# A merged stage of Fourier products and attention maxima: padded rows, doubled head dimension, another interleave

### Which function is being tuned?

```python
# 8 query heads, 2 key heads, head dimension 64, 16 meta tokens + 2048 tokens
def gqa_block(q_blk, k, v):
    s = jnp.einsum('bkgqd,bksd->bkgqs', q_blk, k).astype(jnp.float32) * (HEAD_DIM ** -0.5)
    p = jax.nn.softmax(s, axis=-1)
    return jnp.einsum('bkgqs,bksd->bkgqd', p.astype(v.dtype), v)
...
f_out = fourier_branch(f_in, w_fmix[i], b_fmix[i]) * jax.nn.silu(f_gate)
a_out = attention_branch(q, k, v, q_norm_g[i], k_norm_g[i], cos, sin, n_tok) * jax.nn.silu(a_gate)
```

### What does the change do?

The row tiles of the Fourier job are 128 rows high instead of 115 (there are still nine; the last has 9 rows instead of 113, and the rest of it is set to zero so that all nine products take 128 rows). Queries and keys are loaded twice, into partitions 0 to 63 and 64 to 127, so that a score matmul takes 128 rows and gives twice the score; the maxima are then scaled by -0.5. The Fourier steps begin after unit 24 instead of 12, and the pattern over four units is 1, 1, 1, 2 steps instead of 0, 2, 0, 3. The loads are put in another order: the key heads have a semaphore each, the query heads come later and between the folds, and the second chunk's tables wait for the folds.

```diff
--- before.py
+++ after.py
@@ -467,13 +467,12 @@
 
 
     JT = LF // P + 1
-    JR = -(-(LF + 1) // JT)
-    LAST = LF + 1 - (JT - 1) * JR
+    LAST = LF + 1 - (JT - 1) * P
     GP = FW // P
     SUB = [(0, P), (P, P), (2 * P, KC - 2 * P)]
     UW = 1024
     UNITS = NQ * NT * (S // UW)
-    BEGIN = 12
+    BEGIN = 24
     AFTER_T0, AFTER_T1, AFTER_OUT = 1, 3, 3
     PIECES = 3
 
@@ -484,7 +483,7 @@
         return 2 + c * chunk + 2 * JT * GP + AFTER_T0 + AFTER_T1 + (s + 1) * PIECES
 
     def steps_after(u):
-        return 0 if u < BEGIN or u % 2 == 0 else 3 if u % 4 == 3 else 2
+        return 0 if u < BEGIN else 2 if u % 4 == 3 else 1
 
     def unit_of(n):
 
@@ -512,8 +511,8 @@
         osb = st.sb("osb", [P, 2, FW])
         lo = st.sb("lo", [P, 2, FW])
         hi = st.sb("hi", [P, 2, FW])
-        qb = st.sb("qb", [HD, NQ, S], BF16)
-        kb = st.sb("kb", [HD, NKV, L], BF16)
+        qb = st.sb("qb", [2 * HD, NQ, S], BF16)
+        kb = st.sb("kb", [2 * HD, NKV, L], BF16)
         mx = st.sb("mx", [P, NQ * NT, 3])
         neg = st.sb("neg", [P, NQ * NT])
         negT = st.sb("negT", [NQ * NT, P])
@@ -538,7 +537,7 @@
         o_ready = st.sem("o_ready")
         out_ready = st.sem("out_ready")
         stored = [st.sem(f"stored{k}") for k in range(2)]
-        k_loaded = st.sem("k_loaded")
+        k_loaded = [st.sem(f"k_loaded{g}") for g in range(NKV)]
         q_loaded = [st.sem(f"q_loaded{h}") for h in range(NQ)]
         u_done = st.sem("u_done")
         m_done = st.sem("m_done")
@@ -557,13 +556,13 @@
                 def tables(c):
                     for t, table in enumerate(("dft_cos", "dft_sin")):
                         at = slice(c * KC, (c + 1) * KC)
-                        whole = (JT - 1) * JR
-                        sp.dma_start(tab[0:JR, c % 2, t, 0:JT - 1], d[table][0:whole, at].rearrange("(j p) k -> p j k", p=JR)).then_inc(t_loaded[c], 16)
+                        whole = (JT - 1) * P
+                        sp.dma_start(tab[:, c % 2, t, 0:JT - 1], d[table][0:whole, at].rearrange("(j p) k -> p j k", p=P)).then_inc(t_loaded[c], 16)
                         sp.dma_start(tab[0:LAST, c % 2, t, JT - 1], d[table][whole:whole + LAST, at]).then_inc(t_loaded[c], 16)
 
                 for j in range(JT):
-                    n = JR if j < JT - 1 else LAST
-                    sp.dma_start(f[0:n, j], d["fin"][j * JR:j * JR + n]).then_inc(f_loaded[j], 16)
+                    n = P if j < JT - 1 else LAST
+                    sp.dma_start(f[0:n, j], d["fin"][j * P:j * P + n]).then_inc(f_loaded[j], 16)
                 sp.wait_ge(set_done, 1)
                 sp.dma_start(cdsd[:], d["cdsd"]).then_inc(c_loaded, 16)
                 for c in range(GP):
@@ -573,6 +572,7 @@
                 sp.dma_start(bias[:], d["b_fmix"].rearrange("a g c -> a (g c)")).then_inc(c_loaded, 16)
                 sp.dma_start(ident[:], d["ident"]).then_inc(c_loaded, 16)
                 tables(0)
+                sp.wait_ge(folded, 2 * JT)
                 tables(1)
                 for n in range(NC * len(SUB)):
                     c, (s0, w) = n // len(SUB), SUB[n % len(SUB)]
@@ -591,26 +591,37 @@
 
             @block.gpsimd
             def _(pool):
-                pool.dma_start(kb[:], d["hT"][NQ * HD:NH * HD].rearrange("(g c) s -> c g s", c=HD)).then_inc(k_loaded, 16)
-                for h in range(2):
-                    pool.dma_start(qb[:, h], d["hT"][h * HD:(h + 1) * HD, 0:S]).then_inc(q_loaded[h], 16)
+                def load_q(h):
+
+                    for a in range(2):
+                        pool.dma_start(qb[a * HD:(a + 1) * HD, h], d["hT"][h * HD:(h + 1) * HD, 0:S]).then_inc(q_loaded[h], 16)
+
+                for g in range(NKV):
+                    for a in range(2):
+                        pool.dma_start(kb[a * HD:(a + 1) * HD, g], d["hT"][(NQ + g) * HD:(NQ + g + 1) * HD]).then_inc(k_loaded[g], 16)
+                    if g == 0:
+                        load_q(0)
                 pool.wait_ge(i_loaded, 32)
+                pool.wait_ge(set_done, 1)
                 for j in range(JT):
-                    n = JR if j < JT - 1 else LAST
+                    n = P if j < JT - 1 else LAST
                     pool.indirect_dma_start(o[0:n, j], None, d["fin"],
                                             bass.IndirectOffsetOnAxis(back_in[0:n, j:j + 1], 0)).then_inc(r_loaded[j], 16)
-                for h in range(2, NQ):
-                    pool.dma_start(qb[:, h], d["hT"][h * HD:(h + 1) * HD, 0:S]).then_inc(q_loaded[h], 16)
+                load_q(1)
                 pool.wait_ge(r_loaded[0], 16)
                 nc.gpsimd.memset(o[0:1, 0], 0.0).then_inc(r_set, 1)
                 pool.wait_ge(r_set, 1)
                 for j in range(JT):
-                    n = JR if j < JT - 1 else LAST
+                    n = P if j < JT - 1 else LAST
                     pool.wait_ge(f_loaded[j], 16)
                     pool.wait_ge(r_loaded[j], 16)
                     nc.gpsimd.tensor_tensor(e[0:n, j], f[0:n, j], o[0:n, j], ALU.add).then_inc(folded, 1)
                     pool.wait_ge(folded, 2 * j + 1)
                     nc.gpsimd.tensor_tensor(o[0:n, j], f[0:n, j], o[0:n, j], ALU.subtract).then_inc(folded, 1)
+                    if j == 3:
+                        load_q(2)
+                for h in range(3, NQ):
+                    load_q(h)
                 for n in range(NC * len(SUB)):
                     c, (s0, w) = n // len(SUB), SUB[n % len(SUB)]
                     m = w - (c * KC + s0 + w == LF)
@@ -623,6 +634,9 @@
             @block.vector
             def _(dve):
                 nc.vector.memset(wf[:], 0.0)
+                nc.vector.memset(tab[:, :, :, JT - 1], 0.0)
+                nc.vector.memset(e[:, JT - 1], 0.0)
+                nc.vector.memset(o[:, JT - 1], 0.0)
                 nc.vector.memset(ones[:], 1.0).then_inc(set_done, 1)
                 dve.sem_inc(m_done, 2)
 
@@ -649,7 +663,7 @@
                 dve.wait_ge(m_done, UNITS + 4)
                 nc.vector.reduce_max(neg[:], mx[:], AX_X).then_inc(n_step, 1)
                 dve.wait_ge(n_step, 1)
-                nc.vector.tensor_scalar(neg[:], neg[:], -1.0, None, ALU.mult).then_inc(n_step, 1)
+                nc.vector.tensor_scalar(neg[:], neg[:], -0.5, None, ALU.mult).then_inc(n_step, 1)
                 dve.wait_ge(n_done, 1)
                 nc.vector.tensor_copy(negT[:], psG[0][:, 0:P]).then_inc(n_ready, 1)
 
@@ -689,14 +703,13 @@
                         pe.wait_ge(t_loaded[c], 64)
                         for t, src in enumerate((e, o)):
                             for j in range(JT):
-                                n = JR if j < JT - 1 else LAST
                                 if c == 0:
                                     pe.wait_ge(folded, 2 * j + 1 + t)
                                 for h in range(GP):
                                     if t and j == 0:
                                         pe.wait_ge(g_ready, 2 * GP * c + h + 1)
-                                    mm = nc.tensor.matmul(psG[h][:, 0:KC], src[0:n, j, h * P:(h + 1) * P],
-                                                          tab[0:n, c % 2, t, j], start=(j == 0), stop=(j == JT - 1))
+                                    mm = nc.tensor.matmul(psG[h][:, 0:KC], src[:, j, h * P:(h + 1) * P],
+                                                          tab[:, c % 2, t, j], start=(j == 0), stop=(j == JT - 1))
                                     if j == JT - 1 and h == GP - 1:
                                         mm.then_inc(g_done, 1)
                                     yield
@@ -722,11 +735,11 @@
                             yield
 
                 work = fourier()
-                pe.wait_ge(k_loaded, 16)
                 for u in range(UNITS):
                     h, t, half = u // (2 * NT), u // 2 % NT, u % 2
                     if u % (2 * NT) == 0:
-                        pe.wait_ge(q_loaded[h], 16)
+                        pe.wait_ge(k_loaded[h // (NQ // NKV)], 32)
+                        pe.wait_ge(q_loaded[h], 32)
                     pe.wait_ge(m_done, u + 1)
                     for c in range(0, UW, 512):
                         k0 = half * UW + c
@@ -3320,7 +3333,7 @@
     turn = 2 * np.pi * np.outer(np.arange(HD), np.arange(HD)) / HD
     c["cdsd"] = np.stack([np.kron(np.eye(2), np.cos(turn)), np.kron(np.eye(2), np.sin(turn))], axis=1).astype(np.float32)
     p = np.arange(P)[:, None]
-    c["fourier_back_in"] = np.minimum(L - 1, np.maximum(0, L - (115 * np.arange(LF // P + 1)[None, :] + p))).astype(np.int32)
+    c["fourier_back_in"] = np.minimum(L - 1, np.maximum(0, L - (P * np.arange(LF // P + 1)[None, :] + p))).astype(np.int32)
     c["fourier_back_out"] = np.maximum(0, L - META - (1 + p + np.array([[q * KC + s * P for q in range(NC) for s in range(3)]]))).astype(np.int32)
     c["mask_st"] = np.where(np.arange(P)[:, None] <= np.arange(P)[None, :], 0.0, -1e30).astype(np.float32)
```

### Where does the old version spend its time?

How to read it: one execution, slowest core, us unless ns; L and a number is a source line. 1 busy time by engine, 2 the same in 40 slices (tenths; PEclk the granted TensorE clock), 3 DMA queues, 4 the chain that set the end, 5 groups by cost and what they waited for, 6 DMA issues and landing times. The chain is left out here.

```text
span 5560.4 us, 59472 instructions
## 1 busy us (share of the span) xinstructions
PE 4430.4 (80%) x19029; PEld 3132.4 (56%) x19029; DVE 2546.0 (46%) x3996; ACT 1791.9 (32%) x3689; POOL 928.5 (17%) x973
## 2 busy tenths in 40 slices
PE   6996689699997959965549999634578579999688
PEld 5885234366665848842016666434466567777476
DVE  4554557666664321035975445435533412222255
ACT  2221000388886222232105445312221111211255
POOL 0002000000000100000002122056600143333110
PEclk9998768699998979977558778767788589999799
DMA  3123100200002521134111110032144189999632
GB/s 111 62 69 76 50 28 17 47 23 23 23 23 76 178 99 64 56 95 124 34 43 41 22 36 7 7 93 79 58 163 141 38 324 367 367 367 363 231 114 99
DMA packets 247350, 589.56 MB, mean 106 GB/s; under 512 B 66881, under 2 KB 128519, under 8 KB 218315
## 3 DMA queue, kind: packets, MB, share of 16 engines
q1 hardware_dynamic: 194599, 313.01, 17.6%
q0 software_dynamic: 52656, 275.42, 14.0%
HBM read 458.76 MB, written 132.19 MB: 106 GB/s over the span
## 5 line engine op out<-in xcount | busy, mean ns | idle before, releaser
L999 DVE TENSOR_TENSOR C_el<-C_e,C_eh 128x512 fp32r<-128x512 f32 (+1 forms) x544 | 373.3, 691 | 254.3 <-ACT C_eh L1031 252.3
L642 DVE TENSOR_REDUCE B_mx<-B_ps 128x1 f32<-128x1024 f32 x256 | 299.7, 1219 | 166.3 <-PE B_ps L733 166.3
L1030 ACT ACTIVATE C_e<-C_psS 128x512 f32<-128x512 f32 (+1 forms) x544 | 326.9, 601 | 149.8 <-PE C_psS L1051 118.6
L1031 ACT ACTIVATE C_eh<-C_psS 128x512 fp32r<-128x512 f32 (+1 forms) x544 | 322.8, 593 | 0.0
L337 PE MATMUL A_psG<-A_wh,A_uh 128*128 128x512 f32 (+1 forms) x656 | 252.0, 384 | 22.6 <-DVE A_late L447 8.2
L2966 DVE COPY X_xT<-X_psT 128x512 f32<-128x512 f32 x64 | 44.2, 691 | 487.8 <-PE X_psT L2864 487.8
L833 PE MATMUL M_ps<-M_kb,M_qb 96*128 96x512 bf16 (+2 forms) x320 | 147.2, 555 | 149.0 <-DVE M_mx L859 78.8
L1050 PE MATMUL C_psS<-C_qs,C_kh 128*128 128x512 f32 (+1 forms) x544 | 220.6, 406 | 47.3 <-DVE C_qs L978 40.4
L338 PE MATMUL A_psG<-A_wl,A_uh 128*128 128x512 f32 (+1 forms) x656 | 248.5, 379 | 0.0
L339 PE MATMUL A_psG<-A_wh,A_ul 128*128 128x512 f32 (+1 forms) x656 | 248.4, 379 | 0.0
L2875 PE MATMUL X_psG<-X_wg,X_xT 128*128 128x256 f32 x1024 | 233.5, 381 | 5.6 <-DMA X_wu<-in_w_up_e,X_ix 5.4
(11 more groups left out here) (505 smaller groups left out, 10182.7 us busy)
## 6 DMA issues: line engine op xcount, KB each, us to landing
y<-X_y SPq DMA_DIRECT2D x64, 512.0 KB, 4.3
L_xs<-xm SPq DMA_DIRECT2D x64, 256.0 KB
A_late<-in_w_in SPq DMA_DIRECT2D x8, 1152.0 KB, 5.1
A_x<-in_x SPq DMA_DIRECT2D x16, 512.0 KB
gates<-A_late SPq DMA_DIRECT2D x16, 512.0 KB, 2.7
C_qq<-hT POOLq DMA_DIRECT2D x32, 256.0 KB
O_mixed<-attn SPq DMA_DIRECT2D x32, 256.0 KB, 3.6
O_gt<-gates SPq DMA_DIRECT2D x16, 512.0 KB, 4.7
```

Source lines behind the costliest of these rows:

```text
L642: nc.vector.reduce_max(mx[:, u // 2, u % 2:u % 2 + 1], ps[u % 2][:], AX_X).then_inc(m_done, 1)
L999: nc.vector.tensor_tensor(el[0:rows, slot], e[0:rows, slot], eh[0:rows, slot], ALU.subtract).then_inc(el_done, 1)
L1030: nc.scalar.activation(e[0:rows, slot], psS[slot][0:rows], ACT.Exp)
L1031: nc.scalar.activation(eh[0:rows, slot], psS[slot][0:rows], ACT.Exp).then_inc(e_done, 1)
```

### What were the times without the change?

| what | value |
|---|---|
| median of three runs | 5553.61 us |
| the profiled execution, its own time | 5561.98 us |
| its span in the profile | 5560.4 us |
| TensorE busy, whole span | 4430.4 us (80%) |
| VectorE busy, whole span | 2546.0 us (46%) |
| mean granted clock, whole span | 0.838 |
| first and last score matmul of the stage | 524.3 and 1009.7 us |
| 256 maxima (L642), mean of one | 1219 ns |
| VectorE idle before these maxima, waiting for scores | 166.3 us |
| first Fourier product (L698) | 604.7 us |

### What did the forecast say?

Bounds in turn: VectorE idling for scores at full clock, TensorE full at half clock, TensorE waiting for tables before the first product. 30 + 10 + 14 - 6 - 3 = 45 us off 5553.6: about 5508 us, range 5474 to 5538.

### Faster or slower?

New time over old: 0.9724, so faster.

| what | before | after |
|---|---|---|
| median | 5555.43 us (4 runs) | 5401.88 us (4 runs, 5397.81 to 5406.51) |
| ratio of the times, 95% interval | | 0.9724 [0.9707, 0.9742] |
| the profiled execution, its own time | 5561.98 us | 5401.97 us |
| its span in the profile | 5560.4 us | 5400.4 us |
| stage begins (setup of its first loads) | 513 us | 513 us |

The kernel became faster by 154 us, and the stage alone holds it: its last copy comes 161.6 us earlier, and what follows it takes about 4545 us instead of 4543. Read along the stage, 49.7 us came before the first product, about 98 us in the Fourier part (371 us before, 273 us after), and about 14 us in the tail, where fewer units are left over.

A forecast was written before the change was run, and what follows sets the result against it.

The forecast's parts named there:

- Early products: Before the first product, while TensorE waits for constants and tables: twelve more units of 1.17 us fit, 14 us off.
- the doubled loads: Twice the bytes of queries and keys delay the first unit about 3 us and share DMA engines; 6 us charged.
- The middle stop: Stores stand behind the third chunk's tables, the output waits 21.69 us; it stays and grows by 3 us.
- Spreading the products: At full clock, spreading the same five products removes 0.7 of VectorE's 0.84 us idling per cycle: 30 us off.
- The clock: At half clock, rows all in use may bring the clock back sooner after a stop: 10 us credited, 30 possible.
- The way to the other side: Doubled late query loads collide with first tables: first product 40 us later, middle stop 25 us longer, ending near 5574.

### Why was the prediction wrong?

The direction was right, the size was not: 5508 us with a range of 5474 to 5538 us was predicted, 5401.88 us measured, a gain of 154 us and not 45.

The main cause, outright: two things that had little to do with the pattern of steps carried the gain, each worth about half of it when it is taken out, and the pattern gained only on top of them. The prediction gave the first nothing and the second 10 us. First, transfers of 115 and 113 rows kept only a part of the DMA engines busy (share 0.33 and 0.07), those of 128 rows all of them. With the tiles put back to 115 rows alone the changed kernel took 5486.47 us, 85 us more. Second, score matmuls on all 128 rows let TensorE load the next weights while a matmul runs and brought the granted clock back soon after a stop. With the scores put back to 64 rows alone it took 5482.71 us, 81 us more. With the old pattern alone put back it took 5430.9 us, 29 us more. The three add up to 195 and not 154 us, since they count for more when the others are there; put alone into the kernel before, cut transfers gained 57 us, full score rows 28 us, and the pattern cost 218 us.

- **Early products.** The prediction took the wait for the first tables as given and only fitted twelve more units into it (14 us, less 6 us for the doubled loads). This is a step that failed, and with the middle stop the largest term left out. The first product came 49.7 us earlier (604.7 to 555.0 us). A window of the kernel before pointed to it (575 to 600 us): 2.21 us of TensorE work in 25 with a DMA share of 0.24, loads that use a quarter of the engines while all else waits for them. With the loads of the input tiles and tables in the kernel before cut into 112 rows and the rest, and nothing else changed, the first product came at 569.8 us and the kernel took 57 us less than the unchanged one beside it.
- **The middle stop.** It was to stay and grow by 3 us. It shrank: the output that waited 21.69 us waits 4.78 us. The stores stand behind the third chunk's tables, as the prediction said, but these hold the queue for 3 us and not for 23. Cutting the 115-row transfers alone brought the wait to 4.65 us.
- **Spreading the products.** It was to bring 30 us, on the ground that TensorE's work in four units keeps its length. That step is wrong in its mechanism. With 64-row scores each change between scores and products exposes a weight load, and the new pattern has eight changes in four units instead of four. At full clock the cycle of four units was 5.52 us before, about 5.22 us with full rows and the old pattern, 5.82 us (605.33 to 611.15) with 64-row scores and the new pattern, and 4.68 us with both. The new pattern alone made the kernel before 218 us slower (5772.74 us), as TensorE then stayed at half clock. That the credit of 30 us is close to the 29 us measured in the changed kernel is luck: there full rows came with it.
- **The clock.** It got 10 us, with 30 called possible. From the first product to the last output the time at half clock fell from 136 to 15 us. In the kernel before some 10 maxima pass in 25 us at half clock and 18 to 20 at full clock, so 121 us less at half clock are worth at most 54 to 61 us, as an estimate from these windows; the part of the 121 us in which TensorE stood still is worth nothing by itself. With full-row scores as the only change it fell from 136 to 38 us, which ties it to the rows; the whole kernel then gained only 28 us, as the doubled loads delayed the first product by 16 us.
- **The way to the other side,** doubled loads that collide with the first tables, did not come about in the changed kernel: its tables were in place when unit 24 was done. With the scores doubled in the kernel before, in the old order of loads, the first product came 16.4 us later and the wait in the middle grew by 4.5 us. With the changed kernel's own order of loads but tiles of 115 rows the first product came 9 us later than in the kernel before (613.9 us), so the full-height transfers did more against the collision than the order.

What stays open: with 64-row scores and the new pattern the clock was at half for 79 us where the products had 128 rows and loads came early (the changed kernel with the scores put back), but for 548 us where products had 115 rows and loads came late (the kernel before with the new pattern). The traces point to the rows of the products: in the second kernel the clock stayed at 0.50 through 115 us in which hardly anything was loaded, and in the first it rose some 10 us after the same work had begun again. No run changed these rows alone, and why they would matter to the clock isn't shown. Nor were the new order of the loads and the later start of the products, after unit 24, tried by themselves.

### What carries over to other kernels?

Where a load holds up a stage, read the DMA share beside it: a share far below 1 with one queue at work points to the shape of the transfer, and a cut at a multiple of 16 rows (here 112) is a cheap test. Where TensorE alternates between matmuls of different row counts, look whether its weight loads start together with their matmul; interleave finely only when they are hidden, for otherwise each change costs and the finer pattern can be far worse. The parts of such a change don't simply add up: the same pattern took 29 us off the time beside full-row scores and added 218 us beside 64-row scores and 115-row products.

### What did the runs show of the hardware that was not expected?

- A load of 115 rows held the DMA share at 0.33 and one of 113 rows at 0.07; the same bytes cut at 112 rows gave 1.03 and 0.96, and tables of 128 rows 1.06.
- Next to a 64-row bf16 matmul the weights of a 115-row or 128-row float32 product were not loaded ahead; next to a 128-row one they were. At full clock a unit with one 128-row product took 1.31 us beside 64-row scores and 1.01 us beside 128-row scores.
- A TensorE that is listed as busy for 25.00 of 25 us can stay at 1.2 GHz: with 64-row scores, a 115-row product behind every unit and exposed weight loads it did so for nearly all of 575 us. With 128-row scores and the same pattern and 115-row products it came back to 2.4 GHz soon after the middle stop (which ended at 730.17 us): the granted clock was 0.86 from 735 to 740 us and 1.00 from 740 us on.
